# Expert value rows: scaled by ScalarE and summed by transposes, in place of matmuls with diagonal weights

**Profiler page.** One profiled execution on the slowest core, in us unless ns is written; L12 is line 12 of the kernel. 1 busy time (PEld: TensorE's weight loads), 2 busy tenths in 40 slices (PEclk: granted clock), 3 DMA queues, 4 the chain that ended last, 5 costly groups with the idle time before them and its releaser, 6 DMA issues.

```text
span 1705.4 us, 18671 instructions
## 1 busy us (share of the span) xinstructions
PE 1427.1 (84%) x5274; PEld 813.2 (48%) x5274; DVE 1003.6 (59%) x2462; ACT 474.8 (28%) x1459; POOL 1179.6 (69%) x1099
## 2 busy tenths in 40 slices
PE   8999887888777899988787799989878877787775
PEld 7887544455442565454344466545444432233332
DVE  3257777767765534537777824654667864444444
ACT  0213233333232222432333321441333231111112
POOL 0027688777777756776777766786777787777774
PEclk9999999999999999999999999989999998999998
DMA  9629999999999999999999999999999999999997
GB/s 336 195 76 355 367 331 334 378 373 354 350 399 403 392 390 393 371 369 390 400 397 384 391 374 389 388 335 370 391 403 333 362 345 370 397 410 410 409 410 301
DMA packets 224237, 619.30 MB, mean 363 GB/s; under 512 B 18913, under 2 KB 90651, under 8 KB 224155
## 3 DMA queue, kind: packets, MB, share of 16 engines
q0 software_dynamic: 147456, 536.94, 82.1%
q1 hardware_dynamic: 76699, 81.36, 14.3%
HBM read 617.17 MB, written 1.05 MB: 363 GB/s over the span
## 4 chain that ended last, share of the span: by engine, by line
PE 35%; POOL 20%; issue 14%; DVE 13%; DMA 11%; ACT 6%; POOLq 1%; SPq 0%; DVEq 0%; ACTq 0%
PE acc L743 17%; PE tile L704 14%; POOL v_ring L483 10%; POOL u_ring L483 10%; DMA u_ring<-in_peer_u_dram,idx_now 9%; DVE u_ring L939 5%; ACT diag L564 3%; DMA v_ring<-in_peer_v_dram,idx_now 2%; ACT gelus L558 2%; PE tile L840 1%; PE tile L726 1%; PE tile L867 1%; DVE cand L1200 0%; DVE cand L1205 0%; DVE picked L1207 0%
## 5 line engine op out<-in xcount | busy, mean ns | idle before, releaser
L743 PE MATMUL acc<-v_ring,diag 128*128 128x512 f32 x2032 | 962.2, 625 | 147.5 <-DMA v_ring<-in_peer_v_dram,idx_now 101.3
L939 DVE CUSTOM_DVE_ANT_0 u_ring<-u_ring,xffn 128x1024 f32<-128x1024 f32 x512 | 605.6, 1222 | 273.1 <-DMA u_ring<-in_peer_u_dram,idx_now 272.3
L483 POOL DMA_INDIRECT v_ring<-in_peer_v_dram,idx_now x512 | 579.8, 1132 | 206.1 <-issue 127.1
L743 PEld LDWEIGHTS acc<-v_ring,diag 128*128 128x128 f32 x2032 | 392.2, 200 | 688.1 <-issue 670.6
L483 POOL DMA_INDIRECT u_ring<-in_peer_u_dram,idx_now x512 | 574.9, 1123 | 192.4 <-issue 131.7
L550 ACT ACTIVATE gelus<-dots 128x8 f32<-128x8 f32 x64 | 13.4, 209 | 783.3 <-DVE dots L939 783.3
L564 ACT ACTIVATE diag<-ident,gelus 128x128 f32<-128x128 f32 x512 | 156.5, 388 | 2.1
L704 PEld LDWEIGHTS tile<-fT,w_ring 128*128 128x128 f32 x960 | 113.8, 195 | 19.8 <-issue 11.0
L704 PE MATMUL tile<-fT,w_ring 128*128 128x128 f32 x960 | 114.7, 279 | 7.9 <-DVE fT L1065 7.9
L1171 DVE MAX8 topv<-tile 128x8 f32<-128x128 f32 x64 | 15.9, 290 | 165.3 <-PE tile L840 165.3
L558 ACT ACTIVATE gelus<-gelus,gates 128x1 f32<-128x1 f32 x512 | 102.0, 281 | 4.8 <-ACT gelus L550 3.1
(11 more groups left out here) (145 smaller groups left out, 953.4 us busy)
## 6 DMA issues: line engine op xcount, KB each, us to landing
w_ring<-in_peer_wq_dram SPq DMA_DIRECT2D x23, 1024.0 KB, 16.6
w_ring<-in_w_out_dram SPq DMA_DIRECT2D x12, 1024.0 KB, 19.3
w_ring<-in_w_kv_dram SPq DMA_DIRECT2D x12, 1024.0 KB, 16.6
u_ring<-in_peer_u_dram,idx_now POOLq DMA_INDIRECT x512, 7.2
v_ring<-in_peer_v_dram,idx_now POOLq DMA_INDIRECT x512, 7.1
w_ring<-in_w_in_b_dram SPq DMA_DIRECT2D x8, 1024.0 KB, 23.5
u_ring<-in_w_in_a_dram SPq DMA_DIRECT2D x4, 1024.0 KB, 12.6
w_ring<-in_w_mem_kv_dram SPq DMA_DIRECT2D x4, 1024.0 KB, 14.3
```

The lines of the kernel that those rows point to most:

```text
L483: pool.indirect_dma_start(ring[:, s, :], None, rows_[:, :], bass.IndirectOffsetOnAxis(idx_now[:, column + s:column + s + 1], 0), element_o ...
L743: ins = pe.matmul(acc[:, 512 * n:512 * n + 512], diag[:, par * G + s, :], v_ring[:, s, 512 * n:512 * n + 512], start=False, stop=False, sk ...
L939: dve.tensor_tensor_reduce(u_ring[:, s, :], u_ring[:, s, :], xffn[:, ph % 2, :], 1.0, 0.0, ALU.mult, ALU.add, dots[:, par * G + s:par * G ...
```

**Starting point.**

| what | value |
|---|---|
| median of 3 runs | 1714.5 us (1711.46 to 1718.54) |
| span of the profiled execution | 1705.4 us |
| TensorE busy | 1427.1 us (84%) |
| VectorE busy | 1003.6 us (59%) |
| ScalarE busy | 474.8 us (28%) |
| GpSimd busy | 1179.6 us (69%) |
| DMA | 619.30 MB, mean 363 GB/s |

**Computes.**

```python
def peer(xn, w_q, sub_keys, u_tab, v_tab):
    ...                                     # scores against sub-keys, two top-16, top-16 of their sums -> idx, g
    def chunk(args):
        xc, ic, gc = args                   # 128 tokens
        u = jnp.take(u_tab, ic, axis=0)
        a = jnp.einsum("cd,chkd->chk", xc, u)
        w = gc * jax.nn.gelu(a, approximate=False)
        vv = jnp.take(v_tab, ic, axis=0)
        return jnp.einsum("chk,chkd->cd", w, vv)
```

**Change tried.** ScalarE multiplies each landed v row by its weight in place; TensorE adds the row's eight 128 x 128 blocks to the accumulator with transposing matmuls, so the accumulator holds the transpose of each block. The seed goes in the same way. Reading the sum therefore takes a copy to SBUF, eight transposes back, and two more copies; this reading is now a step named "sum". The diagonal matrices are gone.

```diff
@@ schedule
-        mix[0] += [rms("norm", c)]
+        mix[0] += [("sum", c), rms("norm", c)]
...
-    side[3, 0] += [("route", 3, 7), ("final", 0)]
+    side[3, 0] += [("route", 3, 7), ("sum", 2), ("final", 0)]
@@ ScalarE, group(q, par, ph, head, slots=G)
                act.wait_ge(gelu_done, q + 1)
-                if not (isinstance(q, int) and q < 2):
-                    act.wait_ge(v_added, G * q - G)
...
                act.wait_ge(act_done, G * q + G)
-                for s in range(G):
-                    act.activation(diag[:, par * G + s, :], ident[:, :], ACT.Copy,
-                                   scale=gelus[:, par * G + s:par * G + s + 1]).then_inc(diag_made, 1)
+                for s in range(slots):
+                    act.wait_ge(v_landed[s], 16 * q + 16)
+                    act.activation(v_ring[:, s, :], v_ring[:, s, :], ACT.Copy,
+                                   scale=gelus[:, par * G + s:par * G + s + 1]).then_inc(v_scaled, 1)
@@ TensorE, seed and group
-                for n in range(2):
-                    pe.matmul(acc[:, 512 * n:512 * n + 512], ident[:, :], xres[:, ph % 2, 512 * n:512 * n + 512],
-                              start=True, stop=False, skip_group_check=True)
+                for k in range(KD):
+                    pe.matmul(acc[:, P * k:P * k + P], xres[:, ph % 2, P * k:P * k + P], ident[:, :],
+                              start=(k % 4 == 0), stop=False, is_transpose=True, skip_group_check=True)
...
-                    pe.wait_ge(diag_made, G * q + s + 1)
-                    pe.wait_ge(v_landed[s], 16 * q + 16)
-                    for n in range(2):
-                        ins = pe.matmul(acc[:, 512 * n:512 * n + 512], diag[:, par * G + s, :],
-                                        v_ring[:, s, 512 * n:512 * n + 512], start=False, stop=False,
-                                        skip_group_check=True)
+                    pe.wait_ge(v_scaled, G * q + s + 1)
+                    for k in range(KD):
+                        ins = pe.matmul(acc[:, P * k:P * k + P], v_ring[:, s, P * k:P * k + P], ident[:, :],
+                                        start=False, stop=False, is_transpose=True, skip_group_check=True)
                     ins.then_inc(v_added, 1)
@@ TensorE, side step "sum"
+                    pe.wait_ge(acc_read, ph + 1)
+                    for i in range(2):
+                        transposes(("xs", ph, i), [xn[:, P * k:P * k + P] for k in range(4 * i, 4 * i + 4)])
@@ VectorE, read_sum(ph)
-                    dve.tensor_copy(xres[:, ph % 2, :], acc[:, :]).then_inc(acc_read, 1)
...
+                dve.tensor_copy(xn[:, :], acc[:, :]).then_inc(acc_read, 1)
+                for i in range(2):
+                    key = ("xs", ph, i)
+                    filled(dve, key)
+                    half = xres[:, ph % 2, 512 * i:512 * i + 512]
+                    if ph < PHASES - 1:
+                        empties(dve.tensor_copy(half, bank(key)[:, :]), key)
...
```

More of the change, by code:

```diff
@@ L167, in step_tiles @@
         return [("q", *step[1:]), ("sc", *step[1:])]
+    if kind == "sum":
+        return [("xs", step[1], i) for i in range(2)]
     return []
-STEPS = PE_START + [s for ph in range(PHASES) for g in range(GROUPS) for s in SIDE[ph, g]]
+STEPS = PE_START + [s for ph in range(PHASES) for g in range(GROUPS) for s in SIDE[ph, g]] + [("sum", PHASES - 1)]
 TILES = [t for s in STEPS for t in step_tiles(s)]
@@ L268, in trunk @@
         probT = sb("probT", [P, 2, 4, P])
-        diag = sb("diag", [P, 2 * G, P])
+        rows = sb("rows", [P, P])
         TAIL = CONV_K - 1
@@ L333, in trunk @@
         gelu_done = sem("gelu_done")
-        diag_made = sem("diag_made")
+        v_scaled = sem("v_scaled")
         acc_read = sem("acc_read")
@@ L425, in _ @@
                             (CW, conv_w[0].rearrange("t (k p) -> (t k) p", p=P))):
-                sp.dma_start(diag[at:at + src.shape[0], 0, :], src).then_inc(rows_landed, 16)
+                sp.dma_start(rows[at:at + src.shape[0], :], src).then_inc(rows_landed, 16)
             def load_gain_row(src):
@@ L544, in _, with group @@
         def _(act):
-            def group(q, par, ph, head):
+            def group(q, par, ph, head, slots=G):
                 gate = gates[:, :, :].rearrange("p a n -> p (a n)")
@@ L680, in _ @@
                     side(step)
-            with act.Fori(1, GROUPS // 2) as i:
+            with act.Fori(1, GROUPS // 2 - 1) as i:
                 for par in range(2):
                     group(i * 2 + (base + par), par, PHASES - 1, i)
+            group(base + GROUPS - 2, 0, PHASES - 1, GROUPS // 2 - 1)
+            group(base + GROUPS - 1, 1, PHASES - 1, GROUPS // 2 - 1, PE_LAST)
             root(("final", 1))
@@ L733, in seed, with group @@
                 emptied(pe, ("out", ph, 3))
-                for n in range(2):
-                    pe.matmul(acc[:, 512 * n:512 * n + 512], ident[:, :], xres[:, ph % 2, 512 * n:512 * n + 512],
-                              start=True, stop=False, skip_group_check=True)
-            def group(q, par, slots=G):
+                for k in range(KD):
+                    pe.matmul(acc[:, P * k:P * k + P], xres[:, ph % 2, P * k:P * k + P], ident[:, :],
+                              start=(k % 4 == 0), stop=False, is_transpose=True, skip_group_check=True)
+            def group(q, slots=G):
                 for s in range(slots):
-                    pe.wait_ge(diag_made, G * q + s + 1)
-                    pe.wait_ge(v_landed[s], 16 * q + 16)
-                    for n in range(2):
-                        ins = pe.matmul(acc[:, 512 * n:512 * n + 512], diag[:, par * G + s, :],
-                                        v_ring[:, s, 512 * n:512 * n + 512], start=False, stop=False,
-                                        skip_group_check=True)
+                    pe.wait_ge(v_scaled, G * q + s + 1)
+                    for k in range(KD):
+                        ins = pe.matmul(acc[:, P * k:P * k + P], v_ring[:, s, P * k:P * k + P], ident[:, :],
+                                        start=False, stop=False, is_transpose=True, skip_group_check=True)
                     ins.then_inc(v_added, 1)
@@ L752, in side @@
                     t = take(("gains",))
-                    done(pe.transpose(t[:, 0:NROW], diag[0:NROW, 0, :], ident[0:NROW, 0:NROW]))
+                    done(pe.transpose(t[:, 0:NROW], rows[0:NROW, :], ident[0:NROW, 0:NROW]))
                     for _ in range(WARM_UP):
@@ L822, in side @@
                     tokens_out(step, lambda k: yT[:, k, P * (ph % 2):P * (ph % 2) + P])
+                elif kind == "sum":
+                    ph = step[1]
+                    pe.wait_ge(acc_read, ph + 1)
+                    for i in range(2):
+                        transposes(("xs", ph, i), [xn[:, P * k:P * k + P] for k in range(4 * i, 4 * i + 4)])
                 elif kind == "ffn":
@@ L908, in _ @@
                         seed(ph)
-                    group(GROUPS * ph + g, g % 2)
+                    group(GROUPS * ph + g)
             base = GROUPS * (PHASES - 1)
@@ L915, in _ @@
                     seed(PHASES - 1)
-                group(base + g, g)
+                group(base + g)
             with pe.Fori(1, GROUPS // 2 - 1) as i:
                 for par in range(2):
-                    group(i * 2 + (base + par), par)
-            group(base + GROUPS - 2, 0)
-            group(base + GROUPS - 1, 1, PE_LAST)
+                    group(i * 2 + (base + par))
+            group(base + GROUPS - 2)
+            group(base + GROUPS - 1, PE_LAST)
+            side(("sum", PHASES - 1))
         @block.vector
@@ L943, in read_sum @@
             def read_sum(ph):
-                if ph < PHASES - 1:
-                    dve.wait_ge(v_added, G * GROUPS * (ph + 1))
-                    dve.tensor_copy(xres[:, ph % 2, :], acc[:, :]).then_inc(acc_read, 1)
[L948 to L951, removed]
+                dve.wait_ge(v_added, G * GROUPS * (ph + 1) - (0 if ph < PHASES - 1 else G - PE_LAST))
+                if ph == 1:
+                    filled(dve, ("nT", 0, 1))
+                if ph == PHASES - 1:
+                    dve.wait_ge(out_stored, 16)
+                dve.tensor_copy(xn[:, :], acc[:, :]).then_inc(acc_read, 1)
[5 more added lines that the diff above has]
+                        empties(dve.tensor_copy(half, bank(key)[:, :]), key)
+                    else:
+                        empties(dve.tensor_tensor(half, bank(key)[:, :], u_ring[:, 0, 512 * i:512 * i + 512], ALU.add),
+                                key)
+                    emptied(dve, key)
             def add_last():
@@ L1068, in side @@
                     route(*step[1:])
+                elif kind == "sum":
+                    read_sum(step[1])
                 elif kind == "final":
@@ L1215, in route @@
                 if ph >= 2:
-                    dve.wait_ge(diag_made, G * GROUPS * (ph - 1))
```

(7 more changed lines are left out.)

**Predicted.** Outside the last quarter, a chain across engines per group of eight slots was taken to set the pace. 1714.5 us plus 506 for 44 longer laps plus 5 for reading sums gave about 2220 us, range 2080 to 2350.

**Effect.** Run time went up by 39.0%.

The changed kernel takes 2376.7 us (median of 4 runs, 2374.2 to 2403.7) against 1713.0 us for the kernel before on the same chip (four runs; the 1714.5 us above is of the first three): a ratio of 1.390, 95% interval 1.382 to 1.398. It is slower by 664 us. The forecast was slower, 2220 us with a range of 2080 to 2350: the direction was right, the size fell short, and the time lies above the range.

What follows compares the result with a forecast made beforehand.

Steps and rivals of the forecast that it cites:

- The main cause: ScalarE's in-order stream: it waits for each value row before the side step's copies, lengthening a routing lap by 12.8 us.
- TensorE's saving: Sums on TensorE: eight transposes take 1.04 us against 1.96 us for a slot's four matmul records, off the path.
- The last phase: Last quarter of the run: almost no side steps, so the wait hides behind the next rows' transfers.
- the size of the lap: Group with a routing step, first dots to next dots: grows from 23.5 us to 36.3 us.
- lap start to landing of the last row: Value row 7 of a routing group: lands 25.5 us into the lap.
- The 5 us: Value row's transfer from request to landing: 5 us instead of 10.2, with the transfers less crowded.
- copy and scores, to the start of top-k: ScalarE's copy of pq and TensorE's scores, after the last row is scaled: 1.2 us.
- routing on VectorE, to the next dots: VectorE's top-k and routing before the next group's dots: 8.6 us.
- the discount from 12.8 to 11.5 us: Average charge for some 44 of 64 groups: 11.5 us, as some laps are bound otherwise; 506 us in all.
- The reading of the sums: Extra transposes when a sum is read: perhaps 5 us in all.
- The scaling itself: ScalarE scaling one value row: about 1 us, estimated from 0.36 us for 256 columns.
- The strongest way to the other side: Rows land before ScalarE needs them; laps stay 23.5 us, POOL's waits go: about 1670 us; chance of faster 0.03.

**Why the direction was right and the size too small.**

**The main cause, as the prediction had it.** ScalarE's queue is in order. The change made it wait for each of a group's eight value rows before the side step's copies, which TensorE's scores and then VectorE's top-k need; and since VectorE makes the next dots only after its side step, and those dots release the next gathers, the wait for the last row became a link in a closed loop: gather, scaling, scores, top-k, dots, and the next gather. This is shown twice, each time against 1709.7 us for the kernel before: with that wait added alone, and nothing scaled or transposed, the time was 2389.8 us (ratio 1.400); with the scaling and the transposes kept, and the scaling only moved behind the side steps, it was 1726.8 us (ratio 1.008). So nearly all of the 664 us is the place of the wait, and not the new work.

**What TensorE's saving was worth.** The prediction called it off the path. The sums fell from 962 to 615 us of TensorE's busy time. With the scaling moved behind the side steps, and the transposes still in, the kernel was no faster than before, but 0.8% slower. So the cheaper sums gave no net gain in that order either; what they gave by themselves, without the scaling, was not measured. What limits that kernel was not taken apart. Its DMA engines are busy all the time in its second and third phases (share 1.00 and 373 GB/s from 530 to 1370 us), but so they were in the kernel before (1.01 and 380 GB/s), so cheaper sums may have had little to win; that was not tested.

**The last phase.** It was expected to stay as it was, because it has almost no side steps, and it did. A lap is the time from VectorE's first dot of one group to its first dot of the next. The last phase's laps grew by 17.8 us in all, and the first of them, the only one with side steps, by 20.1 (26.6 to 46.7); from the third group on they are 19 to 25 us in both kernels.

**The step that failed: the size of the lap.** The prediction let a lap with a routing step grow from 23.5 us to 36.3, the sum of four terms, and then charged 11.5 us in place of these 12.8 to each of 44 laps. Both steps came out too small. The lap read in the trace (1180.23 to 1219.36 us) is 39.1 us:

| term | forecast | measured |
|---|---|---|
| lap start to landing of the last row | 25.5 | 27.7 |
| last row's landing to the copy of pq | 1.0 | 1.1 |
| copy and scores, to the start of top-k | 1.2 | 1.7 |
| routing on VectorE, to the next dots | 8.6 | 8.6 |
| lap | 36.3 | 39.1 |

The landing is the larger miss, 2.2 us: the row was requested at 21.6 us, not 20.5, and took 6.1 us from request to landing, not 5. The 5 us was a guess from "less crowded" transfers that no row of the kernel before gave. The transfers were less crowded, as it said (the DMA engines' share in this lap is 0.66, against 1.03 in the lap of the kernel before) and the row's time did fall from 10.2 us, but not so far: in the last six laps of the second phase, whose side step is a routing step alone, it was 5.8 to 7.2 us. The copy and scores take 0.5 us more, because the scores run at the lower clock: their four records took 1.19 us at a granted clock of 0.50, and 0.68 us at 1.00 in the kernel before.

The second miss is the discount from 12.8 to 11.5 us, taken "as some laps are bound otherwise". The 44 laps grew by 15.7 us on average (12 to 23 us, 689 us in all), just as those six routing laps did (23.7 to 39.4), so there was nothing to discount. The laps whose side steps give VectorE nothing to wait for from ScalarE were short before and got shorter (16.6 us became 11.6, and 15.2 became 10.4), but five such laps took back only some 20 us in the run. In all: 2.8 us of the lap and 1.3 us of the discount, times 44, are 180 us, and less these 20 they are the 157 us between the forecast and the measured time, within a few us.

A small term was low too. The reading of the sums was put at 5 us; with the wait out of the way the three laps in which a sum is read for the next phase were 2.6, 3.4 and 6.7 us longer than before the change, about 13 us, which was not separated from the scatter of the laps.

**The scaling itself.** It was put at about 1 us a row, from 0.36 us for 256 columns (by columns alone that would be 1.4), and measured at 1.15 us (508 rows, 577 us). The Trainium skill, ScalarE: Activation LUTs, section What ACT_TABLE_LOAD costs, gives about 280 ns plus 0.833 ns per column for an activation with one operand of one value per partition, as the weight is here; for 1024 columns that is an estimate of 1.13 us, and the trace agrees, with 1.15.

**The strongest way to the other side** was that value rows would land before ScalarE needs them, with a time of about 1670 us. It did not happen: ScalarE waited for them 385 times, 640 us in all. Its price was too low as well: with the side steps no longer behind the rows, the time was 1726.8 us.

**What to carry to other kernels.**

When work moves to another engine, look first at where its new wait stands in that engine's in-order stream, and only then at its busy time: here 554 us of scaling (in place of 157 us of diagonals) behind the side steps, together with the transposes, cost 0.8%, and one wait in front of them, with no work at all, cost 40%. An operand that arrives late is best waited for after everything that others need from the same engine. And where a lap repeats 44 times, the time of the last transfer from request to landing deserves a range of its own in the forecast, since every microsecond of it is counted 44 times.

**What the runs showed of the hardware.**

TensorE's granted clock was lower after the change. In the last phase of the kernel before, 1400 to 1680 us, it was 0.90 with TensorE busy 211.5 of 280 us. The first line here is a stretch of the last phase after the change, in which TensorE did nothing but these transposes, and the second its phases 2 and 3 (columns: stretch, its length, busy time and instruction count of PE, PEld, DVE, ACT and POOL, granted clock, DMA share, GB/s):

```profile
2050.00:2350.00 300.00, 184.01 (x929) 158.63 (x928) 149.01 (x243) 150.55 (x237) 230.02 (x240) 0.66 1.00 392
```

```profile
753.00:2005.00 1252.00, 560.53 (x3721) 514.08 (x3722) 488.57 (x1208) 475.76 (x785) 610.35 (x558) 0.69 0.71 254
```

A granted clock of 0.66 is a mix of the two levels, 1.2 and 2.4 GHz, and the timeline of that stretch shows a slot's eight transposes at 1.09 us (2198.23 us, granted clock 1.00) and at 1.97 us (2200.78 us, 0.50). The Trainium skill, TensorE: Matmul & The Clock Gate, section Part 4: PE-mode transpose, says that transpose mode does not count as TensorE work in the same way, and that the full clock does not come on with it. This trace agrees with the lower clock but not with the rest: the full level came back again and again between transposes alone. TensorE was also idle more than before, so the trace doesn't tell whether the transposes or the idle time lowered the clock. In this phase it cost nothing that shows: a slot's rows come every 2.56 us, either length fits, and the laps are as long as before.

In the kernel before, eight transposes in a row took 1.04 us and are recorded as one instruction each, while a 128x512 float32 matmul is recorded as two: per slot that is 1.2 us of busy time after the change in place of 1.9.
